# Step boundary of a chunked gated-delta recurrence: decay sums for all partitions, one product for keys and queries, another order

## What was changed

Decay steps (`TRILA`) of a step are made in the step before it, under the name `NEXT`. In steps with queries `G` is now the product for all partitions alone, in bank pair 2, and `SUB` reads it in two halves of 64 partitions; the product for 64 columns stays in steps without queries, in pair 3. `G` comes first in a step. `KK` makes keys and queries in one product with two blocks of 64 columns, into pair 0. `KTOK` and `VTOK` have other bank pairs and wait for other events of the step before. `L`, `PM`, `PT` and `TT0` are done by direction. `Y0` and `Y1` of VectorE come ahead of `S1f` and `S1b`. The lists of event names follow the new order; that part of the diff is left out.

```diff
--- before.py
+++ after.py
@@ -1551,33 +1552,51 @@
 
                 if step == 0:
                     pe.wait_ge(l2_ok, 2 * DH)
+                    needs("dve", "TRILA")
                 else:
-                    needs("dve", "X1" if step - 1 >= CTX // P else "S1b", step - 1)
+                    needs("dve", "NEXT", step - 1)
+                if x:
+                    needs("dve", "S1b", step - 1)
+                    for c, rows in enumerate(CHUNKS):
+                        mm = pe.matmul(by_chunk(2)[:, c], ones[rows, :], E[rows, :, :], start=True, stop=True)
+                else:
+                    for d in range(2):
+                        for rows in CHUNKS:
+                            mm = pe.matmul(blocks(3)[rows, d], ones[rows, 0:CHUNK], E[rows, d * DH:(d + 1) * DH, :],
+                                           start=True, stop=True)
+                says("G", mm)
+
+                def keys_and_queries(un, rows):
+                    h, t0 = un % DH, tokens(un, rows).start
+                    a = kT_at + h * NT * P + t0
+                    n = qT_at + h * S + xtokens(un, rows).start - a
+                    return arena[:, a:a + 2 * n].rearrange("p (b n) -> p b n", n=n)[:, :, 0:CHUNK]
+
                 key = lambda un, rows: kT[:, un % DH, tokens(un, rows)]
-                says("KK", small(1, key, key))
-                if x:
-                    says("QK", small(2, key, lambda un, rows: qT[:, un % DH, xtokens(un, rows)]))
-                needs("dve", "TRILA")
-                for d in range(2):
+                if step:
+                    needs("dve", "U", step - 1)
+                for un in range(U8):
                     for rows in CHUNKS:
-                        mm = pe.matmul(blocks(0)[rows, d], ones[rows, 0:CHUNK], E[rows, d * DH:(d + 1) * DH, :],
-                                       start=True, stop=True)
-                says("G", mm)
-                if x:
-                    for c, rows in enumerate(CHUNKS):
-                        mm = pe.matmul(by_chunk(3)[:, c], ones[rows, :], E[rows, :, :], start=True, stop=True)
-                    says("GX", mm)
-                    needs("act", "EG")
-                says("KTOK", transposed(3, lambda un: kT[:, un % DH, cols(un)]))
-                needs("dve", "SUB")
-                says("VTOK", transposed(0, lambda un: vT[:, un % DH, cols(un)]))
+                        if x:
+                            mm = pe.matmul(pair(0)[rows, un, :], key(un, rows), keys_and_queries(un, rows), start=True, stop=True)
+                        else:
+                            mm = pe.matmul(pair(0)[rows, un, 0:CHUNK], key(un, rows), key(un, rows), start=True, stop=True)
+                says("KK", mm)
+                if step:
+                    needs("dve", "Y1" if step - 1 >= CTX // P else "S1b", step - 1)
+                says("KTOK", transposed(3 if x else 2, lambda un: kT[:, un % DH, cols(un)]))
+                if step:
+                    needs("dve", "X1" if step - 1 >= CTX // P else "VN1b", step - 1)
+                says("VTOK", transposed(1, lambda un: vT[:, un % DH, cols(un)]))
 
                 needs("dve", "LT")
                 same_block = lambda un, rows: ident[rows, rows]
-                says("L", small(1, lambda un, rows: ETS[rows, un, :], same_block))
-                needs("dve", "PM")
-                says("PT", small(2, lambda un, rows: PA[rows, un, :], same_block))
-                needs("act", "PT")
+                for d, units in DIRS.items():
+                    says(f"L{d}", small(0, lambda un, rows: ETS[rows, un, :], same_block, units))
+                needs("act", "EG" if x else "KTOK")
+                for d, units in DIRS.items():
+                    needs("dve", f"PM{d}")
+                    says(f"PT{d}", small(2, lambda un, rows: PA[rows, un, :], same_block, units))
 
                 Ps, PTs = (PA, PB), (PTA, PTB)
                 for r in range(1, 6):
@@ -1585,6 +1604,8 @@
                     for d, units in DIRS.items():
                         if r > 1:
                             needs("dve", f"SQT{r - 1}{d}")
+                        else:
+                            needs("act", f"PT{d}")
                         says(f"SQ{r}{d}", small(3, lambda un, rows: pt0[rows, un, :], lambda un, rows: p0[rows, un, :], units))
                     if r < 5:
                         for d, units in DIRS.items():
@@ -1592,7 +1613,7 @@
                                                      units))
                     for d, units in DIRS.items():
                         needs("act", f"SQ{r}{d}")
-                        needs("dve", f"TT{r - 1}{d}" if r > 1 else "TT0")
+                        needs("dve", f"TT{r - 1}{d}")
                         says(f"TT{r}{d}", small(1 if r % 2 else 2, lambda un, rows: p1[rows, un, :],
                                                 lambda un, rows: TT[rows, un, :], units))
                 needs("dve", "TT5b")
@@ -2295,17 +2316,17 @@
                 def says(name, ins):
                     delta.says("act", step, name, ins)
 
-                if x:
-                    needs("pe", "GX")
-                    says("EG", A1(EG, by_chunk(3), ACT.Exp))
                 needs("dve", "MIN")
                 says("E", A1(E, GD, ACT.Exp))
+                if x:
+                    says("EG", A1(EG, by_chunk(2), ACT.Exp))
                 needs("pe", "KTOK")
-                says("KTOK", A1(KD, pair(3), ACT.Copy))
+                says("KTOK", A1(KD, pair(3 if x else 2), ACT.Copy))
                 needs("pe", "VTOK")
-                says("VTOK", A1(VB, pair(0), ACT.Copy))
-                needs("pe", "PT")
-                says("PT", A1(by_dir(PTA), blocks(2), ACT.Copy))
+                says("VTOK", A1(VB, pair(1), ACT.Copy))
+                for d, units in DIRS.items():
+                    needs("pe", f"PT{d}")
+                    says(f"PT{d}", A1(PTA[:, units, :], blocks(2)[:, "fb".index(d)], ACT.Copy))
                 for r in range(1, 6):
                     for d, units in DIRS.items():
                         needs("pe", f"SQ{r}{d}")
@@ -2999,27 +3020,37 @@
                 def says(name, ins):
                     delta.says("dve", step, name, ins)
 
+                def decay_steps(at):
+                    return V.tensor_tensor(by_dir(E), each_dir(tri), each_col(la[:, at, :]), ALU.mult)
+
                 if step == 0:
                     dve.wait_ge(pl_ok, POOL_STEPS[-1])
-                if step and step - 1 >= CTX // P:
-                    needs("pool", "QKD", step - 1)
-                says("TRILA", V.tensor_tensor(by_dir(E), each_dir(tri), each_col(la[:, step, :]), ALU.mult))
-                needs("pe", "KK")
-                says("KKM", V.tensor_tensor(by_dir(ETS), blocks(1), each_dir(strict), ALU.mult))
+                    says("TRILA", decay_steps(0))
+                needs("pe", "G")
                 if x:
-                    needs("pe", "QK")
-                    says("QKM", V.tensor_tensor(by_dir(ETI), blocks(2), each_dir(tri), ALU.mult))
-                needs("pe", "G")
-                says("SUB", V.tensor_tensor(by_dir(GD), blocks(0), each_col(gsum[:, step, :]), ALU.subtract))
+                    for c, rows in enumerate(CHUNKS):
+                        own = gsum[rows, step, :].unsqueeze(2).broadcast_to([CHUNK, U8, CHUNK])
+                        v = V.tensor_tensor(GD[rows], by_chunk(2)[rows, c], own, ALU.subtract)
+                else:
+                    v = V.tensor_tensor(by_dir(GD), blocks(3), each_col(gsum[:, step, :]), ALU.subtract)
+                says("SUB", v)
                 needs("dve", "SUB")
                 says("MIN", V.tensor_scalar(GD, GD, 0.0, None, ALU.min))
+                needs("pe", "KK")
+                says("KKM", V.tensor_tensor(by_dir(ETS), by_dir(pair(0)[:, :, 0:CHUNK]), each_dir(strict), ALU.mult))
+                if x:
+                    says("QKM", V.tensor_tensor(by_dir(ETI), by_dir(pair(0)[:, :, CHUNK:P]), each_dir(tri), ALU.mult))
                 needs("act", "E")
                 needs("dve", "KKM")
                 says("LT", V.tensor_tensor(ETS, ETS, E, ALU.mult))
-                needs("pe", "L")
-                says("PM", V.tensor_tensor(by_dir(PA), blocks(1), each_col(nbeta[:, step, :]), ALU.mult))
-                needs("act", "PT")
-                says("TT0", V.tensor_tensor(TT, PTA, eye.unsqueeze(1).broadcast_to([P, U8, CHUNK]), ALU.add))
+                for d, units in DIRS.items():
+                    needs("pe", f"L{d}")
+                    nb = nbeta[:, step, units].unsqueeze(2).broadcast_to([P, DH, CHUNK])
+                    says(f"PM{d}", V.tensor_tensor(PA[:, units, :], blocks(0)[:, "fb".index(d)], nb, ALU.mult))
+                for d, units in DIRS.items():
+                    needs("act", f"PT{d}")
+                    says(f"TT0{d}", V.tensor_tensor(TT[:, units, :], PTA[:, units, :],
```

(24 more changed lines are left out.)

## The computation

```python
def chunk_gated_delta(q, k, v, log_a, beta, s0):
    ...
    g = jnp.cumsum(log_a..., axis=-1)                       # within a chunk of 64
    decay = jnp.where(incl, jnp.exp(jnp.minimum(g[..., :, None] - g[..., None, :], 0.0)), 0.0)
    k_beta = kc * bc
    m = jnp.where(idx[:, None] > idx[None, :], jnp.einsum('bhnik,bhnjk->bhnij', k_beta, kc) * decay, 0.0)
    p = -m
    t_inv = eye + p
    for _ in range(CHUNK.bit_length() - 2):
        p = p @ p
        t_inv = t_inv @ (eye + p)
    w_blk = jnp.einsum('bhnij,bhnjk->bhnik', t_inv, k_beta * jnp.exp(g)[..., None])
    u_blk = jnp.einsum('bhnij,bhnjv->bhniv', t_inv, vc * bc)
    k_tail = kc * jnp.exp(g_last - g)[..., None]
    ...
    def advance(s, w_n, u_n, kt_n, sd_n):
        u_new = u_n - jnp.einsum('bhik,bhkv->bhiv', w_n, s)
        return s * sd_n + jnp.einsum('bhik,bhiv->bhkv', kt_n, u_new), u_new
    ...
    q_dec = qc * jnp.exp(g)[..., None]
    qk = jnp.einsum('bhnik,bhnjk->bhnij', qc, kc) * decay
    def out_step(s, xs):
        ...
        s_next, u_new = advance(s, w_n, u_n, kt_n, sd_n)
        o_n = jnp.einsum('bhik,bhkv->bhiv', qd_n, s) + jnp.einsum('bhij,bhjv->bhiv', qk_n, u_new)
        return s_next, o_n
```

## Baseline

| | |
|---|---|
| median of 3 runs | 2733.68 us (2730.01 to 2734.14) |
| profiled execution, its own time | 2736.12 us |
| its span in the trace | 2734.0 us |
| PE busy in the span | 2580.2 us (94%) |
| DVE, ACT, POOL busy | 1206.2, 707.5, 152.7 us |
| recurrence in the trace, start of the decay steps of step 0 to start of the last addition | 1896.9 to 2155.8 us |
| mean granted TensorE clock of the span | 0.973 |

### Profiler output for the unedited kernel

How to read it: one execution, slowest core, us unless ns; L and a number is a source line. 1 busy time by engine, 2 the same in 40 slices (tenths; PEclk the granted TensorE clock), 3 DMA queues, 4 the chain that set the end, 5 groups by cost and what they waited for, 6 DMA issues and landing times.

```text
span 2734.0 us, 34062 instructions
## 1 busy us (share of the span) xinstructions
PE 2580.2 (94%) x14686; PEld 1691.5 (62%) x14686; DVE 1206.2 (44%) x1917; ACT 707.5 (26%) x1129; POOL 152.7 (6%) x102
## 2 busy tenths in 40 slices
PE   7989999999999999999999998998888979999997
PEld 4446676888885446676888884565887744444332
DVE  5963546433346963446533443433545431211112
ACT  2242343322222252243323223114221131101101
POOL 0000000000000000000000001601232110000000
PEclk9999999999999999999999998989999989999998
DMA  4334212223322334212323323101000229999997
GB/s 154 89 124 154 93 62 62 79 84 109 101 77 94 89 123 151 96 47 77 93 84 109 93 85 118 62 31 62 3 3 2 94 93 360 421 421 421 421 422 308
DMA packets 243387, 380.58 MB, mean 139 GB/s; under 512 B 21769, under 2 KB 182822, under 8 KB 218534
## 3 DMA queue, kind: packets, MB, share of 16 engines
q1 hardware_dynamic: 242876, 378.08, 38.6%
q10 hardware_dynamic: 362, 0.33, 0.0%
HBM read 376.28 MB, written 2.10 MB: 138 GB/s over the span
## 4 chain that ended last, share of the span: by engine, by line
PE 85%; DMA 7%; DVE 4%; ACT 3%; issue 1%; SPq 0%; DVEq 0%; ACTq 0%
PE banks L1024 33%; PE banks L959 11%; PE banks L1805 8%; PE banks L1407 7%; PE banks L1539 4%; PE banks L1007 2%; DMA arena<-in_w_gate 2%; DMA ring<-in_w_gate 2%; PE banks L1649 2%; PE banks L1063 1%; PE banks L1011 1%; PE banks L1297 1%; PE banks L1271 1%; PE banks L1188 1%; PE banks L1751 1%; DMA arena<-in_w_up 1%
## 5 line engine op out<-in xcount | busy, mean ns | idle before, releaser
L2068 ACT ACTIVATE w_hi<-ring 128x2048 fp32r<-128x2048 f32 (+1 forms) x100 | 174.6, 1746 | 424.0 <-PE banks L1024 424.0
L2549 DVE TENSOR_TENSOR w_lo<-ring,w_hi 128x2048 fp32r<-128x2048 f32 (+1 forms) x96 | 198.6, 2069 | 149.6 <-ACT w_hi L2068 148.3
L1024 PE MATMUL banks<-ffn_x_hi,w_hi 128*128 128x512 f32 x640 | 249.0, 389 | 0.0
L1024 PE MATMUL banks<-ffn_x_lo,w_hi 128*128 128x512 f32 x640 | 249.0, 389 | 0.0
L1024 PE MATMUL banks<-ffn_x_hi,w_lo 128*128 128x512 f32 x640 | 249.0, 389 | 0.0
L2673 DVE SCALAR_TENSOR_TENSOR arena<-arena,taps 128x512 f32<-128x512 f32 x240 | 166.1, 746 | 2.5
L2875 DVE TENSOR_TENSOR squares<-gates,banks 128x512 f32<-128x512 f32 x44 | 30.3, 688 | 278.4 <-PE banks L1024 262.3
L1407 PE MATMUL banks<-zT,ring 128*128 128x512 f32 x320 | 146.3, 615 | 2.5 <-ACT zT L2198 1.7
L959 PE MATMUL banks<-xT,ring 128*128 128x512 f32 x320 | 139.1, 594 | 0.5 <-ACT taps L1944 0.5
L1024 PE MATMUL banks<-ffn_hidden_hi,w_hi 128*128 128x512 f32 x352 | 138.4, 393 | 0.0
L1024 PE MATMUL banks<-ffn_hidden_hi,w_lo 128*128 128x512 f32 x352 | 137.1, 389 | 0.0
(11 more groups left out here) (443 smaller groups left out, 4291.9 us busy)
## 6 DMA issues: line engine op xcount, KB each, us to landing
ring<-in_ffn_w_in SPq DMA_DIRECT2D x88, 512.0 KB, 5.0
ring<-in_w_down SPq DMA_DIRECT2D x30, 1024.0 KB, 24.0
arena<-in_w_gate SPq DMA_DIRECT2D x29, 1024.0 KB, 24.0
arena<-in_w_up SPq DMA_DIRECT2D x29, 1024.0 KB, 23.2
ring<-in_w_gate SPq DMA_DIRECT2D x26, 1024.0 KB, 22.9
ring<-in_w_up SPq DMA_DIRECT2D x26, 1024.0 KB, 23.7
arena<-in_w_down SPq DMA_DIRECT2D x26, 1024.0 KB, 25.6
ring<-in_w_mod SPq DMA_DIRECT2D x24, 1024.0 KB, 7.3
```

Source lines behind the costliest of these rows:

```text
L1024: mm = pe.matmul(bank[:, :], weights(wp, k), rhs(rp, k), start=(k == 0 and wp == rp), stop=(k == n - 1 and wp == 1))
L2068: nc.scalar.activation(hi[:, 0:m], raw[n % 2][:, 0:m], ACT.Copy).then_inc(f_hi.sem, 1)
L2549: ins = V.tensor_tensor(lo[:, 0:m], raw[n % 2][:, 0:m], hi[:, 0:m].bitcast(F32), ALU.subtract)
```

## A guess before measuring

TensorE was taken to bound the recurrence, mostly waiting where the change acts. Gains of 23 (boundaries), 6 (first three steps) and 1.4 us (last step) sum to 30.5, less 1.5 for waits: 29 us, so 2704.7 us, range 2697 to 2717.

## On the chip

Change in run time: -1.0%.

| | before | after |
|---|---|---|
| median | 2733.91 us (4 runs, 2730.01 to 2735.57) | 2706.74 us (4 runs, 2704.06 to 2707.64) |
| profiled execution / its span | 2736.12 / 2734.0 us | 2707.64 / 2705.8 us |
| ratio after to before | | 0.990, 95% interval 0.9888 to 0.9912 |
| period of a step with queries, first squaring to first squaring | 46.67, 45.54, 46.74 us | 38.95, 38.96, 38.94 us |

The kernel became 27.2 us faster. The gain sits in the recurrence. From the start of its first decay steps to the first product over all heads behind it (the product for the root mean square of the output) it takes 1896.94 to 2160.71 = 263.8 us before, and 1896.33 to 2132.49 = 236.2 us after: 27.6 us.

A forecast was written before the change was run, and what follows sets the result against it.

The forecast's parts named there:

- the step boundary was bound by waits: Between steps with queries TensorE mostly waits: 2.84 us idle for four VectorE additions, then 3.68 us for products that took 2.09.
- 7.7 us at each of three such boundaries, 23 together: Last product to next step's first squaring: 6.3 us gained up to the transposes of L, 1.4 after, three times.
- 6.3 us were forecast: Boundary between steps with queries: transposes of L start about 6.3 us after the last product instead of 12.6, gaining 6.3.
- the decay multiply of VectorE: Boundary between steps with queries: the decay multiply was counted at 1.34 us in the sum up to the transposes of L.
- 1.4 us forecast for the split by direction: From the transposes of L to the first squaring: transposes by direction turn 3.8 us into about 2.4, 1.4 gained.
- About 2 us for each of the first three steps: First three steps, with little idle time to remove: about 2 us gained each, 6 together.
- 1.4 us at the end of the last step: End of the recurrence: the last step ends with two additions fewer, 1.4 us gained.
- 1.5 us for new waits: Taken off the whole gain: new waits cost 1.5 us, leaving 29 us.
- The shared product for keys and queries: Boundary between steps with queries: about 2.3 us, taking the pair at full clock and allowing for wider rows.
- feared slow strided read: A slow strided shared product at each of four steps would only eat the gain.
- The forecast way to be slower: Idle opened by the halves drops the clock in all six steps' squarings: 81 us less 29, 2786 us; slower 0.03.

## Afterwards

### Why the prediction held, and which of its terms did not

The kernel went from 2733.9 to 2706.7 us; 2704.7 us with a range of 2697 to 2717 had been forecast. The main cause is that TensorE no longer waits for VectorE's output additions between two steps with queries, and that its clock no longer falls in that wait. With that wait and the old order of the additions put back alone, the changed kernel took 2722.0 us, 15.3 of the 27.2 us. Of the cost of the wait a good part was the clock: in the kernel before, with the stretch filled by needless products and nothing else changed, the three periods (a period is one step with queries, from first squaring to first squaring) lost 6.85 us and the kernel took 2727.1 us. The total came out near the forecast in part by luck: the boundaries gained more than was counted, and the rounds of squaring lost more than was allowed for.

**That the step boundary was bound by waits: right.** TensorE idled 2.84 us, then needed 3.68 us for products that take 2.09 at full clock. The granted clock was 0.50 in just that stretch, 1.00 after the change. The prediction gave the clock of its 16.4 us between last product and first squaring as 0.93, but that figure is of 46 us with a whole step in them; over the 16.4 us themselves (2014.82 to 2031.21) it was 0.79, so the loss to the clock was larger than that reading says. By the Trainium skill, "TensorE: Matmul & The Clock Gate", section "What's actually happening", TensorE's clock is not raised as a boost but throttled by default, and activity releases it. The trace agrees: 1.2 GHz behind the idle stretch, 2.4 GHz once it is filled.

**7.7 us at each of three such boundaries, 23 together: right in sum.** The periods fell by 7.72, 6.58 and 7.80 us, 22.1 together. The middle one gained less since its clock had already come back within the boundary before the change: its decay product took 1.09 us, not 1.97. But the two parts of the 7.7 were mis-sized against each other. Up to the transposes of L 6.3 us were forecast and 7.6 came. Half of that surplus is the decay multiply of VectorE, which took 0.68 us, not 1.34: it now starts before GpSimd does (at 2012.97 against 2013.39 us), where before GpSimd was already at work when it started (2025.55 against 2026.03). The 1.4 us forecast for the split by direction, from there to the first squaring, came (3.79 us became 2.46) and went again within the next 4 us: TensorE waited 0.99 us for the second half of the identity addition, and from the transposes of L to the product behind the rounds only 0.13 us of gain was left.

**This split is the term that missed.** Its gain was counted as if nothing else touched SBUF. With the split undone the kernel took 2710.9 us, so the split is worth about 4 us in all. At the three boundaries it is worth only 0.55 us each, where 1.4 had been counted; most of the rest came in the first step. What is missing went into a collision: each half of the addition, 0.41 us of work where it meets nothing, ended only about 0.3 us after the GpSimd instruction it met, and two halves met two instructions (1.37 and 2.11 us). Whole, the addition met one in the new order and took 2.08 us, where it had taken 0.94 before the change. The cause was tested: with GpSimd held back until the second half was done, and nothing else changed, the kernel took 2699.5 us, 7.2 less, and each step with queries became 1.2 us shorter. The Trainium skill says in "SBUF — State Buffer", section "SBUF: two separate sides", that a VectorE operation with two SBUF inputs and a GpSimd operation that reads SBUF take a shared pair of ports as an exclusive lock, whichever starts first, for the whole instruction. The trace agrees for VectorE behind GpSimd: 3.42 us for the two halves beside two GpSimd instructions, 1.71 with one of them moved away.

**About 2 us for each of the first three steps: right in sum.** The first squaring of step 0 came 2.0 us sooner after the first decay steps (13.24 to 11.23 us), and the two next periods fell by 3.2 and 1.5 us: 6.7 against 6. The parts are less even: the stretches between the rounds of the first three steps gained 3.0 and 3.4 us, and the rounds of the second step lost 1.9 of that (14.03 to 15.91 us).

**1.4 us at the end of the last step: wrong.** VectorE does end 1.4 us sooner after the last product (2.86 to 1.40 us). But TensorE starts output products of 7.13 us right behind that last product, in order, and the product over all heads waits for those. It started 7.07 us behind their start before and 7.06 us after. The gain had been read from VectorE's end and not from the queue of the engine that follows. The first two lines are of the kernel before, the last two of the kernel after:

```profile
2153.64 7.13 PE L1649 MATMUL banks<-arena,ring 128*128 128x512 f32 x16
2160.71 0.64 PE L1451 MATMUL banks<-squares,consts 128*32 128x128 f32 x16
```

```profile
2125.43 7.13 PE L1670 MATMUL banks<-arena,ring 128*128 128x512 f32 x16
2132.49 0.64 PE L1452 MATMUL banks<-squares,consts 128*32 128x128 f32 x16
```

**1.5 us for new waits: right in kind, too small.** From its first squaring to the product behind the rounds, a step with queries grew by 1.0 to 1.2 us (14.04 to 15.24 in the second of them), the second step by 1.9, and the first got 0.2 shorter: 6.3 us over the six steps. In the sums above this is already taken off, except in the last step. It has no boundary behind it, so there the new wait is a plain loss: 30.15 us from its first squaring to the end of its last product became 31.36, 1.2 us.

Together 22.1 + 6.7 - 1.2 = 27.6 us, which is what the two traces show for the recurrence. Nothing of it was lost behind the recurrence: from there to the end both traces take 573.3 us.

**The shared product for keys and queries** had been given 2.3 us. It took 1.97 us, and its parts as separate products took 2.08 us; with them the kernel took 2707.5 us, a difference within the scatter. The feared slow strided read did not show.

**The forecast way to be slower**, a clock that the split makes fall in the rounds of every step, did not come: the granted clock is 1.00 over the rounds of the steps with queries. It does fall in the first step of all, for some us around the start of its rounds, but it did so before the change too (mean 0.50 from 1908.40 to 1912.00 us before, 0.72 from 1906.00 to 1912.00 after).

What stays open is the division of what these experiments do not touch. Putting the wait back cost 15.3 us and undoing the split 4.2; if the two simply add up, that is 19.5 of 27.2 us. They were not undone together. The rest, 7.7 us, would belong to the dropped 64-column decay product (1.08 us at full clock at each of four steps), to the wait for the exponential ahead of the transposes (1.13 us at each of four steps, now 0) and to the early decay steps. The first two alone come to 8.8 us, so the parts do not add up exactly. That is argued from the timelines and was not tried alone.

### What to carry to other kernels

A wait of TensorE of nearly 3 us costs more than its length when the clock falls in it: read the granted clock of the stretch behind every such wait, and compare the same product in a place without one (2.09 against 3.68 us here) before pricing what removes it. Cutting a VectorE operation in two to pipeline it paid about 4 us here although both halves met GpSimd, and 7.2 us more once the second half did not; look at what GpSimd runs at that moment and whether it can start later. A gain at the end of a stage counts only up to the work that the next engine already has in its queue.

### What the runs showed of the hardware that was not expected

- In each of the six idle stretches at these boundaries (2.83 to 2.84 us without a TensorE instruction in the kernel before, 2.89 with the wait put back) the granted clock fell to about 0.50, within the stretch or in the products behind it. In the first step, which has several shorter waits in a row (the longest 1.78 us), it fell as well. Three products that nobody reads (2.84 us of TensorE work) in each idle stretch of the kernel before made the kernel 7.0 us faster.
- Behind the idle stretch the clock can still be high at first: with the wait put back in the changed kernel, the product behind 2.89 us of idle time took its full-clock 1.13 and 1.14 us at two of three boundaries, and only the next one ran slow (3.62 and 3.58 for 1.97 us). At the other boundary it was slow itself (2.08 us, clock 0.50).
- A 128x256 addition of two SBUF operands on VectorE took up to 2.11 us beside GpSimd, five times the 0.41 us of the same addition when it met no GpSimd instruction, and the 0.42 us of one that reads PSUM at the same size.
